# Forget-gate logits moved into the first key unit, x tiles 1 to 3 loaded ahead of the first strip's second half, and warming products between

## The chip, the cores and the metric

One Trainium2 chip, 8 cores. Every core runs the same program on its own share of the queries; no core waits for another inside the program. The metric is the device time of the slowest core in microseconds (us). TensorE (PE) multiplies, ScalarE (ACT), VectorE (DVE) and GpSimd (POOL) do the elementwise work, and SyncE (SP) issues most DMAs.

## The reference

The reference is a one-layer decoder on 512 tokens of width 1024:

```python
h = x @ w_in[l]
fq, fk, fv, ff, dq, dk, dv, cq, ck, cv = jnp.split(h, split_points, axis=-1)
fox_out = fox_attention(heads(fq, FOX_HEADS), heads(fk, FOX_HEADS), heads(fv, FOX_HEADS), ff, b_f[l])
...
mix = jnp.concatenate([fox_out, diff_out, dil_out], axis=2).reshape(B, S, MIX_W) @ w_o[l]
x = layer_norm(ALPHA * x + mix, ln1_g[l], ln1_b[l])
x = layer_norm(ALPHA * x + memory_cross_attention(x, mem, w_mq[l], w_mkv[l], w_mo[l]), ln2_g[l], ln2_b[l])
x = layer_norm(ALPHA * x + conv_glu_ffn(x, w_up[l], conv_w[l], conv_b[l], w_down[l]), ln3_g[l], ln3_b[l])
```

What the change touches is `ff`: four columns of `w_in`, one for each forget head. Their logits, `x @ w_in[:, ff]`, go through a log-sigmoid and a running sum over the 512 tokens, and the sums are a bias on the forget heads' scores:

```python
log_f = jax.nn.log_sigmoid(f_logit.astype(jnp.float32) + b_f.astype(jnp.float32))
c = jnp.cumsum(log_f, axis=1).transpose(0, 2, 1)
s = jnp.where(causal, s + cb[..., :, None] - c[..., None, :], NEG_INF)
```

## The kernel before

**Tiling.** Each core computes keys and values of all 512 tokens, and queries of its own 66. The weights come from one long tensor, `stream`, cut into strips of 128x1024 values (512 KB); one strip is one "unit". x, transposed, lies in 8 tiles of 128x512 (256 KB each, `x_raw[:, k]`). To multiply in full precision, every operand is cut in two: a rounded high part (`w_hi`, `x_hi`) and the rest (`w_lo`, `x_lo`). A product is then three: high by high, high by low, low by high. ACT rounds (`round_first_half`, `round_second_half`, `round_tokens`, later `round_strip`), and DVE or POOL subtracts (`low_first_half`, `low_second_half`, `low_tokens`, `split_low`).

**Order.** Units 0 to 3 are keys, 4 to 7 values, 8 to 15 queries, and so on through the output projection, the memory attention and the feed-forward. A key unit is 8 steps over x tile k, three products of 128x128 by 128x512 each, and it holds one PSUM bank. In unit 0 step k waits for `x_lo` of tile k (`x_lo_done`), step 0 also for the low part of the strip's first half and step 4 for that of its second half. Units 0 and 1 are split by DVE, units 2 to 7 by POOL. All engines run their programs in the order written, so nothing overtakes.

**Loads.** SP issues the first half of unit 0, x tile 0, the second half of unit 0, x tiles 1 to 7, unit 1 in two halves, unit 2, `cols` (the parameters, among them the gate columns of `w_in`), units 3 and 4, `tables`, and then the rest. The ring holds 13 strips; a load into a used slot waits until its strip has been split.

**Forget gates.** DVE clears `gate_w`, copies the gate columns out of `cols` into its high part and subtracts for the low part, after it is done with all x tiles and unit 1. `forget_logits(t, k)` multiplies this tile with `x_hi` (t = 0) during unit 2 and with `x_lo` (t = 1) during unit 3: one product more in each step of those two units, 16 in all, into bank 4. DVE reads that bank only behind the low part of the fourth key tile (`low_keys`).

**POOL.** It runs `split_low(2)`, a bias made of `tables` (`make_bias(0)`), `split_low(3)`, `make_bias(1)`, and `split_low(4)` to `split_low(7)`. So the low part of unit 3 stands behind the landing of `tables`.

**Warm-up.** Before unit 0 PE multiplies the identity by itself nine times (`warm_up(WARM_START)`); each shows as two matmul records. Their result is not used.

Of the kernel before, what the change touches and what calls it, by code (L numbers as in the profile page):

```python
# [29 lines left out]
P = 128  # L30
# [39 lines left out]
COL_DIFF_G = COL_GATE_W + KT * FOX  # L70
# [10 lines left out]
WARM_START, WARM_NORMS = 9, (5, 9)  # L81
# [201 lines left out]
def build_layer(nc, stream, x_window, x_query, mem_rows, mem_cols, params, tables, last_norm, gate_sums, out):  # L283
# [8 lines left out]
    with ctx:  # L292
# [351 lines left out]
        def _(pe):  # L644
# [9 lines left out]

            def key_value_unit(n, half, between=None):
# [5 lines left out]
                if kind == "k":  # L661
# [4 lines left out]
                    for k in range(4 * half, 4 * half + 4):  # L666
                        if n <= 1 and k == 0:
                            pe.wait_ge(first_half_lo[n], 1)
                        if n <= 1 and k == KT // 2:
# [4 lines left out]
                        for t, (w, x) in enumerate([(hi, x_hi), (hi, x_lo), (lo, x_hi)]):
                            mm = pe.matmul(ps[:, bank, :], w[:, rows], x[:, k, :], start=(k == 0 and t == 0),  # L675
                                           stop=(k == KT - 1 and t == 2))
                        if n in (2, 3):
                            forget_logits(n - 2, k)
# [450 lines left out]
        def _(act):  # L1129
# [307 lines left out]
        def _(vec):  # L1437
# [435 lines left out]
def build_program(nc):  # L1873
# [8 lines left out]
    params = given("params", [P, N_COLS])  # L1882
    tables = given("tables", [NQ, 3, SEQ])
# [3 lines left out]
    build_layer(nc, stream, x_window, x_query, mem_rows, mem_cols, params, tables, last_norm, gate_sums, out)  # L1887
# [35 lines left out]
def lay_out_params(a, core):  # L1923
# [70 lines left out]
```

## Time and profile before

| | us |
|---|---|
| median of 3 runs | 323.58 (323.58 to 341.94) |
| the profiled execution's own time | 323.64 |
| its span, slowest core (core 3) | 321.7 |
| spans of the eight cores | 319.5 to 321.7 |

The span is the time from the first to the last instruction of a core; the execution's own time is 1.94 us longer than the span of its slowest core. PE is busy in 96% of the span, DVE in 64%, ACT in 53% and POOL in 7%. Times in rows count from the start of the core's span. A row of the timeline ends, in brackets, with the idle time before it and what ended that.

### The profile page before, as it was taken

What the parts mean: (1) busy time and instruction counts of PE and PEld (TensorE: products, weight loads), DVE (VectorE), ACT (ScalarE), POOL (GpSimd) and SP (SyncE); (2) the same over time, 40 slices, a digit from 0 to 9 for tenths busy, and PEclk for the clock granted to TensorE, in tenths of its full rate; (3) what the DMA queues carried; (4) which work ended last, traced back from release to release, by engine and by line L of the source; (5) the groups of instructions that cost most, each with busy time, mean ns of one, the idle gap of its engine ahead of it and who ended that gap; (6) DMA issues with size and microseconds to landing.
All of it is one profiled execution on the core that took longest, in us unless ns stands there. A gap on an engine that the chain in (4) does not pass through costs nothing.

```text
span 321.7 us, 4770 instructions; the slowest of 8 cores (319.5 to 321.7 us)
## 1 busy us (share of the span) xinstructions
PE 307.5 (96%) x1725; PEld 211.1 (66%) x1725; DVE 205.8 (64%) x422; ACT 171.7 (53%) x311; POOL 24.0 (7%) x21
## 2 busy tenths in 40 slices
PE   6799999999999999998999999999899999999991
PEld 5587787766767777666359999876565555555530
DVE  2661153695969658796213446799699999778243
ACT  3553222485455455561115557564599977767240
POOL 0038920500000000000000000000000000000000
PEclk9599999999999999999999999999999999999998
DMA  6899975289200031358999990799999999999801
GB/s 170 310 297 357 317 283 181 96 252 313 91 0 0 2 130 68 130 202 255 293 333 331 344 323 15 235 312 339 354 313 353 309 320 335 352 336 323 302 3 33
DMA packets 21158, 74.91 MB, mean 233 GB/s; under 512 B 2373, under 2 KB 2501, under 8 KB 20813
## 3 DMA queue, kind: packets, MB, share of 16 engines
q1 hardware_dynamic: 20538, 71.30, 67.0%
q10 hardware_dynamic: 597, 3.30, 3.5%
q8 instruction: 14, 0.23, 0.3%
q14 instruction: 9, 0.07, 0.1%
HBM read 74.32 MB, written 0.27 MB: 232 GB/s over the span
## 4 chain that ended last, share of the span: by engine, by line
PE 88%; DVE 5%; DMA 3%; issue 2%; ACT 1%; SPq 1%; DVEq 0%; ACTq 0%
PE ps L1067 19%; PE ps L675 13%; PE ps L693 11%; PE ps L736 10%; PE ps L1096 6%; PE ps L939 4%; PE ps L867 4%; PE ps L999 3%; DMA x_raw<-x_window 3%; PE ps L774 2%; PE ps L983 2%; PE ps L950 2%; PE ps L789 2%; PE ps L814 2%; PE ps L650 1%
## 5 line engine op out<-in xcount | busy, mean ns | idle before, releaser
L1142 ACT ACTIVATE w_hi<-ring 128x1024 fp32r<-128x1024 f32 x51 | 53.5, 1061 | 34.1 <-PE ps L675 10.9
L1459 DVE TENSOR_TENSOR w_lo<-ring,w_hi 128x1024 fp32r<-128x1024 f32 x45 | 55.1, 1243 | 10.8 <-ACT w_hi L1142 10.4
L675 PE MATMUL ps<-x_hi,w_hi 128*128 128x512 f32 x64 | 27.2, 426 | 3.7 <-DVE x_lo L1477 3.6
L675 PE MATMUL ps<-x_hi,w_lo 128*128 128x512 f32 x64 | 26.1, 407 | 0.0
L675 PE MATMUL ps<-x_lo,w_hi 128*128 128x512 f32 x64 | 26.0, 406 | 0.0
L693 PE MATMUL ps<-w_hi,x_hi 128*128 128x512 f32 x64 | 25.9, 405 | 0.0
L693 PE MATMUL ps<-w_hi,x_lo 128*128 128x512 f32 x64 | 25.0, 391 | 0.0
L693 PE MATMUL ps<-w_lo,x_hi 128*128 128x512 f32 x64 | 25.0, 391 | 0.0
L1219 ACT ACTIVATE prob_rows<-prob_rows,neg_max 66x512 f32<-66x512 f32 x20 | 14.3, 717 | 13.7 <-DVE neg_max L1581 13.7
L1510 DVE TENSOR_TENSOR k_lo<-ps,k_hi 128x512 fp32r<-128x512 f32 x8 | 5.5, 692 | 23.4 <-ACT k_hi L1148 23.4
L1392 ACT ACTIVATE bias_rows<-ps,cols 128x64 f32<-128x64 f32 x44 | 15.0, 402 | 9.1 <-PE ps L1076 9.0
L675 PEld LDWEIGHTS ps<-x_hi,w_hi 128*128 128x128 f32 x64 | 12.7, 198 | 10.0 <-issue 3.5
L1067 PE MATMUL ps<-w_hi,in_hi 128*66 128x512 f32 x44 | 17.8, 404 | 0.4 <-ACT in_hi L1287 0.4
L1581 DVE CUSTOM_DVE_ANT_0 prob_rows<-ps,bias_rows 66x512 f32<-66x512 f32 x20 | 13.0, 684 | 7.5 <-issue 7.2
L1067 PE MATMUL ps<-w_hi,in_lo 128*66 128x512 f32 x44 | 17.3, 393 | 0.0
L1067 PE MATMUL ps<-w_lo,in_hi 128*66 128x512 f32 x44 | 17.3, 393 | 0.0
L614 POOL TENSOR_TENSOR w_lo<-ring,w_hi 128x1024 fp32r<-128x1024 f32 x6 | 14.3, 2400 | 18.4 <-ACT w_hi L1142 18.4
L693 PEld LDWEIGHTS ps<-w_hi,x_hi 128*128 128x128 f32 x64 | 12.0, 188 | 4.9 <-issue 2.5
L1459 DVE TENSOR_TENSOR w_lo_more<-ring,w_hi_more 128x1024 fp32r<-128x1024 f32 x11 | 13.4, 1220 | 2.3 <-ACT w_hi_more L1142 2.3
L1812 DVE SCALAR_TENSOR_TENSOR bias_rows<-ps,cols,bias_rows 128x64 f32<-128x64 f32 x44 | 10.4, 279 | 7.1 <-ACT bias_rows L1392 7.1
L867 PE MATMUL ps<-ring,tab_rows 128*68 128x512 f32 x32 | 14.2, 594 | 0.5 <-DVE tab_rows L1700 0.5
L1459 DVE TENSOR_TENSOR w_lo_last<-ring,w_hi_last 128x1024 fp32r<-128x1024 f32 x11 | 13.3, 1220 | 2.1 <-ACT w_hi_last L1142 2.1
(246 smaller groups left out, 664.5 us busy)
## 6 DMA issues: line engine op xcount, KB each, us to landing
ring<-stream SPq DMA_DIRECT2D x97, 512.0 KB, 11.9
extra<-stream SPq DMA_DIRECT2D x19, 512.0 KB, 13.6
prob_rows<-stream SPq DMA_DIRECT2D x6, 512.0 KB, 14.5
forget_rows<-stream SPq DMA_DIRECT2D x6, 512.0 KB, 14.7
x_raw<-x_window SPq DMA_DIRECT2D x8, 256.0 KB, 8.1
ring<-stream SPq DMA_DIRECT2D x4, 256.0 KB, 7.6
mem_t<-mem_cols ACTq DMA_DIRECT2D x1, 1024.0 KB, 12.2
mem_tok<-mem_rows ACTq DMA_DIRECT2D x1, 1024.0 KB, 16.2
```

What stands on the lines that cost most here:

```text
L614: pool.tensor_tensor(part(False, n), slot(u), part(True, n).bitcast(F32), ALU.subtract).then_inc(part_lo_pool, 1)
L675: mm = pe.matmul(ps[:, bank, :], w[:, rows], x[:, k, :], start=(k == 0 and t == 0), stop=(k == KT - 1 and t == 2))
L693: mm = pe.matmul(ps[:, tok, :], x[:, 2 * q + k, ts], w[:, cs], start=(q == 0 and k == 0 and t == 0), stop=(q == 3 and k == 1 and t == 2))
L736: mm = pe.matmul(ps[0:width, banks[h], :], x[:, n, 0:width], w[:, cs], start=(n == 0 and t == 0 and fresh), stop=(n == KT - 1 and t == 2))
L867: mm = pe.matmul(ps[0:NX, MQ_BANKS[h], :], x1[:, n, :], slot(u)[:, 512 * h:512 * (h + 1)], start=(n == 0), stop=(n == KT - 1))
L1067: mm = pe.matmul(ps[0:NQ, UP_BANKS[i % 2], :], x[:, k, 0:NQ], w[:, cs], start=(k == 0 and t == 0), stop=(k == KT - 1 and t == 2))
L1096: mm = pe.matmul(ps[OWN * h:OWN * (h + 1), DOWN_BANK, :], gated[:, i, :], slot(u)[:, 512 * h:512 * (h + 1)], start=False, stop=(i == FT - ...
L1142: act.activation(part(True, n), slot(u), ACT.Copy).then_inc(part_hi, 1)
L1219: act.activation(row, row, ACT.Exp, bias=neg_max[:, m:m + 1], scale=-1.0, accum_out=den[:, m:m + 1]).then_inc(exp_done, 1)
L1392: ins = act.activation(conv[:, i % 2, j, :], ps[:, UP_T_BANKS[g][i % 2], j % 2 * NQ + HALO:(j % 2 + 1) * NQ], ACT.Identity, bias=col(COL_C ...
L1459: vec.tensor_tensor(part(False, n), slot(u), part(True, n).bitcast(F32), ALU.subtract)\
L1581: vec.tensor_tensor_reduce(prob[:, m % 4, :], ps[0:NQ, S_BANK[m], :], bias[:, s % 4, :], -1.0, BIG, ALU.add, ALU.min, neg_max[:, m:m + 1]) ...
```

## The change

PE now runs `forget_logits(0, k)` and `forget_logits(1, k)` behind the three products of step k of unit 0, and units 2 and 3 have none. The warm-up has 11 products in place of 9; 4 more stand behind step 0 of unit 0, and 6 behind step 3. The gate columns leave `cols` for a tensor of their own, `gate_cols` (128 rows of 128 bytes), which ACT loads first of all on its own queue. DVE clears `gate_w` at the start, and makes its two parts behind `x_lo` of tile 0. x tiles 1 to 3 are loaded, rounded and subtracted ahead of unit 0's second half. The number of products by `gate_w` stays 16.

```diff
-COL_DIFF_G = COL_GATE_W + KT * FOX
+COL_DIFF_G = COL_GATE_W
...
-WARM_START, WARM_NORMS = 9, (5, 9)
+WARM_START, WARM_GAPS, WARM_NORMS = 11, {0: 4, 3: 6}, (5, 9)
...
+        gate_raw = sb("gate_raw", [P, KT * FOX])
...
             load_first_half(0)
             load_tokens(0)
+            for k in range(1, KT // 2):
+                load_tokens(k)
             load_second_half(0)
-            for k in range(1, KT):
+            for k in range(KT // 2, KT):
                 load_tokens(k)
...
+            def warm_up(times):
+                for _ in range(times):
+                    pe.matmul(ps[:, 7, 0:P], ident[:, :], ident[:, :], start=True, stop=True)
...
-                        if n in (2, 3):
-                            forget_logits(n - 2, k)
+                        if n == 0:
+                            forget_logits(0, k)
+                            forget_logits(1, k)
+                            warm_up(WARM_GAPS.get(k, 0))
...
+            act.dma_start(gate_raw[:, :], gate_cols).then_inc(gates_loaded, 16)
             act.preload_act_table_set("natural_log_exp_and_others")
...
             round_first_half(0)
             round_tokens(0)
+            for k in range(1, KT // 2):
+                round_tokens(k)
             round_second_half(0)
-            for k in range(1, KT):
+            for k in range(KT // 2, KT):
                 round_tokens(k)
...
+            vec.memset(gate_w[:, :, :].bitcast(F32), 0.0).then_inc(gate_w_split, 1)
...
+            def split_gates():
...
+                given = gate_raw[:, :].rearrange("p (k h) -> p k h", k=KT)
+                vec.wait_ge(gates_loaded, 16)
+                vec.wait_ge(gate_w_split, 1)
+                vec.tensor_copy(gate_w[:, :, 0:FOX], given).then_inc(gate_w_split, 1)
+                vec.wait_ge(gate_w_split, 2)
+                vec.tensor_tensor(gate_w[:, :, GATE_LO:], given, gate_w[:, :, 0:FOX].bitcast(F32), ALU.subtract)\
+                   .then_inc(gate_w_split, 1)
...
             low_first_half(0)
             low_tokens(0)
+            split_gates()
+            for k in range(1, KT // 2):
+                low_tokens(k)
             low_second_half(0)
-            for k in range(1, KT):
+            for k in range(KT // 2, KT):
                 low_tokens(k)
...
-            given = col(COL_GATE_W, KT * FOX).rearrange("p (k h) -> p k h", k=KT)
-            vec.memset(gate_w[:, :, :].bitcast(F32), 0.0).then_inc(gate_w_split, 1)
-            vec.wait_ge(gate_w_split, 1)
-            vec.tensor_copy(gate_w[:, :, 0:FOX], given).then_inc(gate_w_split, 1)
```

**PE, unit 0, before** (each row is an instruction, or so many in a row; `ident` is the identity of the warm-up, and the first row of gates stands behind step 0 of unit 2):

```order
L701 MATMUL ps<-ident 128x128 x9
L675 MATMUL ps<-x_hi,w_hi 128x512
L675 MATMUL ps<-x_lo,w_hi 128x512
L675 MATMUL ps<-x_hi,w_lo 128x512
...
L650 MATMUL ps<-x_hi,gate_w 36x512
```

**PE, unit 0, of the change** (the warm-up, step 0, and behind step 3 the six products):

```order
L661 MATMUL ps<-ident 128x128 x11
L683 MATMUL ps<-x_hi,w_hi 128x512
L683 MATMUL ps<-x_lo,w_hi 128x512
L683 MATMUL ps<-x_hi,w_lo 128x512
L654 MATMUL ps<-x_hi,gate_w 36x512
L654 MATMUL ps<-x_lo,gate_w 36x512
L661 MATMUL ps<-ident 128x128 x4
...
L661 MATMUL ps<-ident 128x128 x6
```

Every step of unit 0 now has five products for three, and those of units 2 and 3 have three for four.

**DVE, first strip and x tiles, before** (L1467 and L1472 are the halves of a strip, L1477 the x tiles):

```order
L1467 TENSOR_TENSOR w_lo<-ring,w_hi 128x512
L1477 TENSOR_TENSOR x_lo<-x_raw,x_hi 128x512
L1472 TENSOR_TENSOR w_lo<-ring,w_hi 128x512
L1477 TENSOR_TENSOR x_lo<-x_raw,x_hi 128x512 x7
...
L1491 MEMSET gate_w 128x288
L1493 CAST gate_w<-cols 128x8x4
L1495 TENSOR_TENSOR gate_w<-cols,gate_w 128x8x4
```

**DVE, the same stretch, of the change:**

```order
L1477 TENSOR_TENSOR w_lo<-ring,w_hi 128x512
L1487 TENSOR_TENSOR x_lo<-x_raw,x_hi 128x512
L1497 CAST gate_w<-gate_raw 128x8x4
L1499 TENSOR_TENSOR gate_w<-gate_raw,gate_w 128x8x4
L1487 TENSOR_TENSOR x_lo<-x_raw,x_hi 128x512 x3
L1482 TENSOR_TENSOR w_lo<-ring,w_hi 128x512
L1487 TENSOR_TENSOR x_lo<-x_raw,x_hi 128x512 x4
```

The gate columns' two operations, behind a wait for their DMA, now stand between x tiles 0 and 1, and three x tiles stand ahead of the second half.

## Rows read from the trace of the kernel before

**Rows 1.** The page: chain that ended last, share of the span by engine.
```profile
PE 88%; DVE 5%; DMA 3%; issue 2%; ACT 1%; SPq 1%; DVEq 0%; ACTq 0%
```
**Rows 2.** Cores: us from first to last instruction, mean granted clock.
```profile
core 3: 321.7 us, clock 0.987
core 4: 321.6 us, clock 0.988
core 5: 319.5 us, clock 0.988
```
**Rows 3.** Chain of waits in order of time, core 3: start us, us, what.
```profile
3.54 9.43 DMA x_raw<-x_window
...
150.18 1.11 PE ps L701 x10
```
**Rows 4.** Timeline of PE, core 3: start us, us, engine, line, operation.
```profile
1.52 4.21 PE L701 MATMUL ps<-ident 128*128 128x128 f32 x18 [1.52 <-POOL ident L606]
...
10.03 0.80 PE L675 MATMUL ps<-x_hi,w_hi 128*128 128x512 f32 x1 [2.55 <-DVE x_lo L1477]
...
14.48 0.77 PE L675 MATMUL ps<-x_hi,w_hi 128*128 128x512 f32 x1 [0.25 <-DVE x_lo L1477]
...
18.12 0.39 PE L675 MATMUL ps<-x_hi,w_hi 128*128 128x512 f32 x1
...
23.56 0.39 PE L675 MATMUL ps<-x_hi,w_hi 128*128 128x512 f32 x1
...
38.42 0.40 PE L693 MATMUL ps<-w_hi,x_hi 128*128 128x512 f32 x1
```
**Rows 5.** Stretches, core 3: busy by engine, then PEclk, DMA share, GB/s.
```profile
11.00:12.00 1.00, 1.00 (x4) 0.76 (x3) 0.25 (x1) 0.00 (x0) 0.00 (x0) 0.50 0.55 197
...
17.00:18.00 1.00, 1.00 (x6) 0.83 (x5) 0.69 (x1) 0.01 (x1) 0.00 (x0) 1.00 0.93 316
```
**Rows 6.** Timeline of ACT, core 3: the first halves, then x tiles 4 to 7.
```profile
3.89 0.63 ACT L1162 ACTIVATE w_hi<-ring 128x512 fp32r<-128x512 f32 x1 [1.87 <-DMA ring<-stream]
...
7.33 0.63 ACT L1166 ACTIVATE w_hi<-ring 128x512 fp32r<-128x512 f32 x1 [1.66 <-DMA ring<-stream]
8.62 1.91 ACT L1170 ACTIVATE x_hi<-x_raw 128x512 fp32r<-128x512 f32 x3 [0.66 <-DMA x_raw<-x_window]
12.99 2.61 ACT L1170 ACTIVATE x_hi<-x_raw 128x512 fp32r<-128x512 f32 x4 [2.46 <-DMA x_raw<-x_window]
```
**Rows 7.** Timeline of DVE, core 3.
```profile
5.71 0.69 DVE L1477 TENSOR_TENSOR x_lo<-x_raw,x_hi 128x512 fp32r<-128x512 f32 x1 [0.46 <-ACT x_hi L1170]
...
19.16 0.18 DVE L1493 CAST gate_w<-cols 128x32 fp32r<-128x32 f32 x1
19.38 2.27 DVE L1495 TENSOR_TENSOR gate_w<-cols,gate_w 128x32 fp32r<-128x32 f32 x1
```
**Rows 8.** Timeline of DVE, core 1: the same subtraction.
```profile
20.75 0.19 DVE L1495 TENSOR_TENSOR gate_w<-cols,gate_w 128x32 fp32r<-128x32 f32 x1
```
**Rows 9.** Timeline of POOL, core 3: split of unit 2, bias, split of unit 3.
```profile
19.18 2.41 POOL L614 TENSOR_TENSOR w_lo<-ring,w_hi 128x1024 fp32r<-128x1024 f32 x1 [17.71 <-ACT w_hi L1142]
...
27.31 2.40 POOL L614 TENSOR_TENSOR w_lo<-ring,w_hi 128x1024 fp32r<-128x1024 f32 x1
```
**Rows 10.** Timeline of POOL, core 4: bias behind its tables, split of unit 3.
```profile
26.19 0.61 POOL L631 TENSOR_SCALAR bias_rows<-tab_rows 66x512 f32<-66x512 f32 x1 [4.94 <-DMA tab_rows<-tables]
...
28.13 2.40 POOL L614 TENSOR_TENSOR w_lo<-ring,w_hi 128x1024 fp32r<-128x1024 f32 x1
```
**Rows 11.** Timeline of PE, core 4: first products of units 3 and 4.
```profile
30.58 0.50 PE L675 MATMUL ps<-x_hi,w_hi 128*128 128x512 f32 x1 [0.23 <-POOL w_lo L614]
...
38.11 0.40 PE L693 MATMUL ps<-w_hi,x_hi 128*128 128x512 f32 x1
```
**Rows 12.** Timeline of PE, core 5: first product of unit 4.
```profile
36.09 0.40 PE L693 MATMUL ps<-w_hi,x_hi 128*128 128x512 f32 x1
```
**Rows 13.** DMA issues: tile, engine, KB, us from issue to landing.
```profile
cols<-params SPq DMA_DIRECT2D x1, 226.5 KB, 10.5
```

More of the change, by code:

```diff
@@ L280, in last_before, with build_layer @@
     return max((j for j in range(n) if banks[j] == banks[n]), default=None)
-def build_layer(nc, stream, x_window, x_query, mem_rows, mem_cols, params, tables, last_norm, gate_sums, out):
+def build_layer(nc, stream, x_window, x_query, mem_rows, mem_cols, params, gate_cols, tables, last_norm, gate_sums, out):
     ctx = ExitStack()
@@ L409, in build_layer @@
         cols_loaded = sem("cols_loaded")
+        gates_loaded = sem("gates_loaded")
         tables_loaded = sem("tables_loaded")
@@ L697, in key_value_unit @@
                     mm.then_inc(split_used, 1)
-            def warm_up(times):
-                for _ in range(times):
-                    pe.matmul(ps[:, 7, 0:P], ident[:, :], ident[:, :], start=True, stop=True)
             def whole_unit(n):
@@ L1489, in _ @@
             vec.wait_ge(cols_loaded, 16)
-            given = col(COL_GATE_W, KT * FOX).rearrange("p (k h) -> p k h", k=KT)
-            vec.memset(gate_w[:, :, :].bitcast(F32), 0.0).then_inc(gate_w_split, 1)
-            vec.wait_ge(gate_w_split, 1)
-            vec.tensor_copy(gate_w[:, :, 0:FOX], given).then_inc(gate_w_split, 1)
-            vec.wait_ge(gate_w_split, 2)
-            vec.tensor_tensor(gate_w[:, :, GATE_LO:], given, gate_w[:, :, 0:FOX].bitcast(F32), ALU.subtract)\
-               .then_inc(gate_w_split, 1)
             w = HD // 2
@@ L1882, in build_program @@
     params = given("params", [P, N_COLS])
+    gate_cols = given("gate_cols", [P, KT * FOX])
     tables = given("tables", [NQ, 3, SEQ])
@@ L1886, in build_program @@
     out = nc.dram_tensor("out", [OWN, D], F32, kind="ExternalOutput").ap()
-    build_layer(nc, stream, x_window, x_query, mem_rows, mem_cols, params, tables, last_norm, gate_sums, out)
+    build_layer(nc, stream, x_window, x_query, mem_rows, mem_cols, params, gate_cols, tables, last_norm, gate_sums, out)
 def lay_out_stream(a):
@@ L1938, in lay_out_params @@
     cols[:, COL_CONV_B:COL_CONV_B + 2 * FT] = by_turns(a["conv_b"][0])
-    ff = 3 * FOX_W
-    cols[:, COL_GATE_W:COL_GATE_W + KT * FOX] = a["w_in"][0][:, ff:ff + FOX].reshape(KT, P, FOX).transpose(1, 0, 2)\
-        .reshape(P, KT * FOX)
     cols[:, COL_DIFF_G] = np.concatenate([a["diff_norm_g"][0]] * 2)
@@ L1973 @@
     a = {name: np.asarray(v) for name, v in inputs.items()}
+    gates = a["w_in"][0][:, 3 * FOX_W:3 * FOX_W + FOX].reshape(KT, P, FOX).transpose(1, 0, 2)
     x_t = np.ascontiguousarray(a["x"][0].T)
@@ L1977 @@
         "stream": lay_out_stream(a),
+        "gate_cols": np.ascontiguousarray(gates).reshape(P, KT * FOX),
         "last_norm": np.repeat(np.stack([a["ln3_g"][0], a["ln3_b"][0]]).reshape(2, 2, D // 2).transpose(1, 0, 2), OWN, axis=0),
```

## The prediction

> **What bounds the kernel now.** I read the shares of the chain first: PE carries 88% of the span and is nearly always the engine that others wait for [rows 1]. So a microsecond is worth something where PE itself waits or does work that could be done while it waits. The chain in order of time says where that is: its first long piece is the DMA of an x tile, issued at 3.54 us and 9.43 us on its way [rows 3]. That is tile 4, which lands at 12.97 us; ACT rounds tiles 4 to 7 from 12.99 us in 2.61 us [rows 6], and PE starts step 4 at 14.48 us [rows 4].
>
> The timeline of PE on core 3 has the rest [rows 4]. The warm-up ends at 5.73 us, step 0 is short, and then PE stands idle for 2.55 us until step 1 at 10.03 us. By then the granted clock is 0.50, the lower level of 1.2 GHz [rows 5], and it is at 1.00 again from 17 us on. Unit 1 starts at 18.12 us, unit 2 at 23.56 us, unit 4 at 38.42 us. From 14.48 us on PE is without a gap.
>
> **The tail is rigid.** From the first product of unit 4 to the end it takes 321.7 - 38.42 = 283.3 us on core 3, 321.6 - 38.11 = 283.5 us on core 4 and 319.5 - 36.09 = 283.4 us on core 5 [rows 2, 4, 11, 12]. Core 5 starts unit 4 2.3 us ahead of core 3 and ends 2.2 us ahead. So what decides is when the latest core begins unit 4; I take 283.3 to 283.5 us for all that follows.
>
> **The two prices on PE.** At the upper clock 24 products take 23.56 - 18.12 = 5.44 us, 0.227 us each, and the 64 products of units 2 and 3 (48 of weights, 16 of gates) take 38.42 - 23.56 = 14.86 us, 0.232 us each [rows 4]. A warming product is 0.22 us at the upper clock (10 records, that is 5 products, in 1.11 us [rows 3]) and at the start 4.21 / 9 = 0.47 us [rows 4].
>
> **Removed.** 16 products of gates leave units 2 and 3: 14.86 - 2 x 5.44 = 3.98 us, all of it on the path that sets the end. The gate operations of DVE at 19 us go too; nothing on PE waited for them.
>
> **Added, core 3, step by step.**
> - *Warm-up of 11:* it ends at 5.73 + 2 x 0.43 = 6.6 us. Tile 0 is ready at 5.71 + 0.69 = 6.40 us [rows 7], so 0.2 us is lost and the gap of 0.8 us ahead of step 0 closes.
> - *Gates on DVE:* copy 0.18 us [rows 7], subtraction between 0.19 us [rows 8] and 2.27 us [rows 7]. The long one began while POOL was splitting unit 2, and ended with it at 21.6 us [rows 9]. At 6.4 us POOL is idle, so I take 0.19 us: gates are ready at about 6.9 us, ahead of the need at 6.6 + 3 x 0.23 = 7.3 us. At 2.27 us tile 1 would be ready at 9.6 us and all the work ahead of tile 4 would end at 14.6 us, 0.1 us too late; that is the other end.
> - *Tiles 1 to 3:* tile 1 moves up to where the second half landed, 7.3 us, from 8.6 us [rows 6]; with 1.4 us for rounding and subtracting it is ready at 8.7 us. Steps 0 to 3 are 20 products, 4.6 us, and 10 warming ones, 2.2 us. Step 0 with its four warming products runs from 6.6 to 8.7 us; steps 1 to 3 to 12.4 us at most, allowing for tile 2 at 10.0 us; the six to 13.7 us. All this is before tile 4 and costs nothing. Without that cover it would cost the 8 gate products and the 10 warming ones, 4.1 us.
> - *Second half:* it now lands about when tile 3 did, ahead of 12.97 us, is split by 12 us and is wanted at 14.48 us: nothing.
> - *Steps 4 to 7:* tile 4's place in SP's queue is the same, so step 4 still starts at 14.48 us. 20 products at 0.232 us end at 19.1 us, where unit 1 started at 18.12 us: 1.0 us later. This is the eight gate products, 1.9 us, less 0.9 us of products that ran at the lower clock before. The tiles come each 0.65 us and a step is 1.16 us, so PE isn't starved.
>
> Core 3: unit 1 at 19.1, unit 2 at 24.6, unit 3 at 30.0, unit 4 at 35.45 us, 3.0 us earlier than before.
>
> **What is late next.** Unit 3's low part is made by POOL, behind the bias that waits for `tables`: ready at 27.31 + 2.40 = 29.71 us on core 3 [rows 9], just ahead of the 30.0 us. On core 4 `tables` end POOL's wait only at 26.19 us and the low part is ready at 28.13 + 2.40 = 30.53 us [rows 10]. There PE waited for it already, 0.23 us, and began unit 3 at 30.58 us [rows 11]. The change does nothing for `tables`: the same bytes go ahead of them. So core 4 keeps its 30.58 us, and gains only the eight gate products of unit 3: unit 4 starts at 30.58 + 5.44 = 36.0 us in place of 38.11 us, 2.1 us earlier. It becomes the slowest core, at 36.0 + 283.5 = 319.5 us. POOL's split of unit 4 comes behind another bias and split, 28.13 - 26.19 + 2.40 = 4.3 us after unit 3's, at 34.9 us, and is in time for 36.0 us.
>
> **The sum.** 321.7 - 319.5 = 2.2 us less span. The profiled execution took 323.64 us, 1.94 us over its span; 319.5 + 1.94 = 321.4 us. The median shown is 323.58 us, the same within 0.1 us, so I forecast **321.4 us**, 0.7% less.
>
> **Where pages speak against it.** At 10.03 us the trace shows PE at half clock after 2.55 us idle [rows 4, 5]; in the changed kernel my largest gap is 0.8 us, ahead of step 4, so I keep the upper clock. The Trainium skill, "TensorE: Matmul & The Clock Gate", section "HAM oscillation — how this bites in real kernels", says that PE falls back to half rate when the DMA wait between groups of products is long beside the work in a group. By that rule the 20 products of steps 4 to 7 would start slow, which is the first rival below; the trace agrees with it for the gap of 2.55 us. A second one: the Trainium skill, "DMA: Bandwidth & Descriptors", section "Specifications", asks for transfers of at least 512 bytes, else the engine reads, modifies and writes. The new load has rows of 128 bytes, so by it `gate_cols` could be late; that is the second rival.
>
> **The rivals.**
> 1. *PE is at the lower clock when tile 4 comes.* If it falls in the wait for tile 1 and recovers as on core 3, where it worked from 10.03 us and was at 1.00 from 17 us at the latest [rows 4, 5], say 6.5 us later, steps 1 to 3 take 15 x 0.427 = 6.4 us, to 15.1 us, the six 1.3 us and steps 4 to 7 4.6 us: unit 1 at 21.0 us, unit 4 at 37.3 us, 1.1 us gained in place of 3.0 us: **322.5 us**. Against: work is dense from 1.5 us on.
> 2. *The gates are late (the one that ends slower).* DVE waits for `gate_cols` ahead of tile 1, so every later tile and both halves queue behind it, and PE behind them. `cols` took 10.5 us to land [rows 13]. Issued at about 0.8 us that is 11.3 us: gates at 11.8, tile 1 at 12.4 us, and PE, idle since 7.3 us, at half clock until about 18 us. Two gate products and four warming ones take it to 14.3 us, steps 1 to 3 to 19.5, the six to 20.8, steps 4 to 7 to 25.4 us. Unit 1 may start 3.98 us later than 18.12 us before the change loses, so this is 3.3 us too late: **326.9 us**. It turns when the landing is later than about 8 us. Against: `cols` stood behind eleven transfers, while the new load is first on ACT's own queue; SP's first, sixteen times as large, landed by 3.9 us [rows 6].
> 3. *POOL binds harder.* If `tables` land 1 us later on some core than the latest did here, that passes on whole: **322.4 us**.
> 4. *POOL doesn't bind.* With `tables` 0.6 us earlier on core 4, what PE does alone decides: 35.5 + 283.4 + 1.94 = **320.8 us**.
>
> **How the numbers follow.** My forecast with its own spread (321.0 to 321.9 us) 0.50; POOL not binding, down to 320.2 us, 0.15; POOL harder or the clock lower on one core, up to 323.3 us, 0.25; late gates or a loss of another kind, above the time before, 0.08; more gain than 3.4 us 0.02. The range 320.2 to 323.3 us leaves out about 1 in 10. A difference of under 2% (6.5 us) is what a measurement of this kernel can hardly tell from none. Even all 3.98 us are 1.2%, and the late gates cost 1.0%: within 2% 0.97, faster 0.01, slower 0.02.
>
> **What would show each step.** Gates' subtraction on DVE near 7 us and about 0.2 us long; the granted clock 1.00 from 7 to 20 us; step 4 at about 14.5 us on core 3 and unit 1 one microsecond later than before; 24 products in unit 2 and unit 3 in 5.44 us each; on the slowest core an idle PE just ahead of unit 3 with POOL's `w_lo` as its end; 283.3 to 283.5 us behind unit 4's first product. I'd be wrong if tile 4 landed at another time, if that tail moved, or if DVE waited for `gate_cols`.

## The result and the profile after

| | before | changed |
|---|---|---|
| median of 15 runs | 323.79 us (322.97 to 343.65) | 322.06 us (320.67 to 342.32) |
| ratio, with its 95% interval | | 0.9951 [0.9934, 0.9968] |
| the profiled execution and its slowest span | 323.64, 321.7 us | 320.67, 318.9 us |

The changed kernel is 0.5% faster; the forecast was 321.4 us, from 320.2 to 323.3 us. Run once more as a control beside e5, e6 and e8 (`e0`), it took 322.39 us, ratio 0.9972 [0.9947, 0.9997].

Under 1 us the ratios don't tell two kernels apart, so I also use what each run lists for its 8 cores: the mean span of the four cores of a die, and the span of the slowest of the four. Only a die whose four cores were all granted a clock above 0.96 counts as a sample, since in some executions of every kernel one die or both run at a lower clock and take some 20 us or more longer, in all those of e1 and e3 and in six of eight of e4, which therefore have no ratio. The experiments ran in three series, each on a chip of its own with the kernel before beside it: e1 to e4; e0, e5, e6 and e8; e9 to e12. The last column is how much sooner than the kernel before of its own series a kernel ends; across series only this column should be compared. With the standard error behind:

| kernel | samples | mean core | slowest of four | sooner than its own before: mean core, slowest |
|---|---|---|---|---|
| before (beside e1 to e4) | 21 | 320.39 ± 0.07 | 321.14 ± 0.12 | |
| before (beside e0, e5, e6, e8) | 53 | 320.46 ± 0.04 | 321.36 ± 0.09 | |
| before (beside e9 to e12) | 32 | 320.61 ± 0.08 | 321.70 ± 0.17 | |
| changed (the comparison above) | 28 | 318.88 ± 0.09 | 319.80 ± 0.19 | not listed |
| changed, again (e0) | 23 | 319.03 ± 0.09 | 320.12 ± 0.22 | 1.4 ± 0.1, 1.2 ± 0.2 |
| e1: gates in units 2 and 3 | 7 | 320.39 ± 0.08 | 321.21 ± 0.15 | 0.0 ± 0.1, -0.1 ± 0.2 |
| e9: the same | 24 | 320.44 ± 0.08 | 321.83 ± 0.21 | 0.2 ± 0.1, -0.1 ± 0.3 |
| e2: no warming between | 17 | 318.71 ± 0.07 | 320.25 ± 0.17 | 1.7 ± 0.1, 0.9 ± 0.2 |
| e3: POOL's tables later | 8 | 318.79 ± 0.13 | 320.06 ± 0.35 | 1.6 ± 0.1, 1.1 ± 0.4 |
| e10: the same | 12 | 318.75 ± 0.11 | 319.48 ± 0.17 | 1.9 ± 0.1, 2.2 ± 0.2 |
| e4: old order of tiles | 10 | 319.11 ± 0.05 | 319.71 ± 0.19 | 1.3 ± 0.1, 1.4 ± 0.2 |
| e5: gate sums early | 23 | 318.74 ± 0.08 | 319.67 ± 0.19 | 1.7 ± 0.1, 1.7 ± 0.2 |
| e6: e3 and e5 together | 20 | 318.40 ± 0.11 | 318.97 ± 0.23 | 2.1 ± 0.1, 2.4 ± 0.2 |
| e8: gates late | 4 | 326.89 ± 0.32 | 327.95 ± 0.45 | -6.4 ± 0.3, -6.6 ± 0.5 |
| e11: e6 without warming between | 12 | 317.90 ± 0.11 | 318.91 ± 0.26 | 2.7 ± 0.1, 2.8 ± 0.3 |
| e12: e6, unit 1's half ahead | 12 | 317.69 ± 0.14 | 318.47 ± 0.42 | 2.9 ± 0.2, 3.2 ± 0.5 |

The spans of the eight cores in the profiled execution of the changed kernel, against 319.5 to 321.7 us before [rows 2]:

```profile
core 2: 318.8 us, clock 0.992
...
core 5: 318.9 us, clock 0.993
```

The timeline of PE on core 5, the slowest (start, duration, engine, line, operation, count, idle time before):

```profile
1.53 5.06 PE L661 MATMUL ps<-ident 128*128 128x128 f32 x22 [1.53 <-POOL ident L610]
6.51 0.71 PE L683 MATMUL ps<-x_hi,w_hi 128*128 128x512 f32 x1
7.53 0.40 PE L654 MATMUL ps<-x_hi,gate_w 128*36 128x512 f32 x1
8.00 1.05 PE L661 MATMUL ps<-ident 128*128 128x128 f32 x8
9.00 0.50 PE L683 MATMUL ps<-x_hi,w_hi 128*128 128x512 f32 x1
...
12.58 1.50 PE L661 MATMUL ps<-ident 128*128 128x128 f32 x12
13.84 0.47 PE L683 MATMUL ps<-x_hi,w_hi 128*128 128x512 f32 x1
...
18.55 0.39 PE L683 MATMUL ps<-x_hi,w_hi 128*128 128x512 f32 x1
...
23.99 0.39 PE L683 MATMUL ps<-x_hi,w_hi 128*128 128x512 f32 x1
...
29.43 0.39 PE L683 MATMUL ps<-x_hi,w_hi 128*128 128x512 f32 x1
...
34.87 0.39 PE L703 MATMUL ps<-w_hi,x_hi 128*128 128x512 f32 x1
```

The 11 warming products end at 6.59 us and step 0 is there at once. There is no idle time in brackets from then on to unit 4: 4 warming products stand at 8.00 us, 6 at 12.58 us, step 4 starts at 13.84 us. Units 1, 2 and 3 start at 18.55, 23.99 and 29.43 us, 5.44 us apart, and unit 4 at 34.87 us; before it was 36.09 to 38.42 us [rows 4, 11, 12]. The clock on this core, by windows (PE busy, PEld, DVE, ACT, POOL, clock, DMA share, GB/s):

```profile
11.00:12.00 1.00, 1.00 (x6) 0.74 (x5) 0.69 (x1) 0.23 (x1) 0.00 (x0) 1.00 0.70 250
17.00:18.00 1.00, 1.00 (x6) 0.72 (x5) 0.00 (x0) 0.74 (x1) 0.00 (x0) 1.00 0.93 359
```

It is 1.00 in both, where the first had 0.50 before [rows 5]. The gates, on ACT's queue and on DVE:

```profile
0.73 0.41 ACTq L1162 DMA_DIRECT2D gate_raw<-gate_cols  x1
6.28 0.17 DVE L1497 CAST gate_w<-gate_raw 128x32 fp32r<-128x32 f32 x1
6.49 0.19 DVE L1499 TENSOR_TENSOR gate_w<-gate_raw,gate_w 128x32 fp32r<-128x32 f32 x1
```

No wait ends at the copy: the load had landed 3.8 us after its issue. The subtraction takes 0.19 us.

So far it went as forecast. But 318.9 - 34.87 = 284.0 us, not 283.3 to 283.5 us. The piece that is new in the chain of waits of core 5, and PE behind it:

```profile
59.25 2.35 DVE w_lo L1469
61.65 0.45 PE L742 MATMUL ps<-w_hi,x_hi 128*66 128x512 f32 x1 [0.42 <-DVE w_lo L1469]
```

The same subtraction takes 1.24 us on average over 45 of them. Here it ran beside POOL, which was making the forget biases (timeline of POOL on core 5):

```profile
56.39 0.69 POOL L630 TENSOR_SCALAR bias_rows<-tab_rows,forget_q 66x512 f32<-66x512 f32 x1 [16.46 <-DMA forget_rows<-gate_sums]
...
58.43 0.70 POOL L630 TENSOR_SCALAR bias_rows<-tab_rows,forget_q 66x512 f32<-66x512 f32 x1
59.22 1.30 POOL L633 TENSOR_TENSOR bias_rows<-bias_rows,forget_rows 66x512 f32<-66x512 f32 x1
60.60 1.15 POOL L646 TENSOR_SCALAR scaled_ident<-ident 128x128 f32<-128x128 f32 x1
```

The two take turns on this core: POOL's operation of 59.22 us ended at 60.52 us, and DVE's of 59.25 us lasted that long and 1.08 us more, to 61.60 us; POOL's next was at work from 60.60 us and done at 61.75 us, just behind DVE. The Trainium skill, "SBUF — State Buffer", section "Who interferes with whom", has the rule: a DVE instruction with two SBUF inputs and a GpSimd one that reads SBUF share a port under an exclusive lock, so that the second stands still until the first is through. The trace agrees, with 2.35 us for 1.24 us.

The same shows over the 16 cores of the two profiled executions of this kernel (the one above and e0). Where POOL's last forget bias was done before DVE began these splits, or at most 0.6 us later, the stretch from unit 4 on took 283.1 to 283.3 us (eight cores); where it was done 1.1 to 5.5 us later, 283.7 to 284.9 us (the other eight).

In the kernel before (core 3) the same work of POOL came at about the same time of the clock, while the query units' splits on DVE came 3.6 us later:

```profile
55.63 0.69 POOL L626 TENSOR_SCALAR bias_rows<-tab_rows,forget_q 66x512 f32<-66x512 f32 x1 [13.65 <-DMA forget_rows<-gate_sums]
...
60.79 0.30 POOL L642 TENSOR_SCALAR scaled_ident<-ident 128x128 f32<-128x128 f32 x1
62.85 4.63 DVE L1459 TENSOR_TENSOR w_lo<-ring,w_hi 128x1024 fp32r<-128x1024 f32 x4 [0.78 <-ACT w_hi L1142]
```

POOL was through at 61.1 us and DVE's splits began at 62.85 us, four in 4.63 us. Now PE and DVE are earlier and POOL is not: it waits for `forget_rows`, the gate sums written to memory and read back to all partitions. ACT's queue shows that round trip, before (core 3) and after (core 5); the sums lie in memory that the trace calls `prob_rows`:

```profile
46.23 0.49 ACTq L1195 DMA_DIRECT2D gate_sums<-prob_rows  x1
49.80 0.30 ACTq L1197 DMA_DIRECT2D forget_rows<-gate_sums  x1
```

```profile
43.80 0.48 ACTq L1204 DMA_DIRECT2D gate_sums<-prob_rows  x1
48.75 0.30 ACTq L1206 DMA_DIRECT2D forget_rows<-gate_sums  x1
```

The write is issued 2.4 us earlier, the read 1.05 us, and the rows arrive at 56.39 us in place of 55.63 us, 0.8 us later: 12.6 us for the round trip, and 9.4 us before. Over the eight cores it took 9.05 to 10.2 us before and 9.8 to 12.7 us in the changed kernel; why it is longer is not shown.

### The profile page after: what moved, and what is told of

Same layout as the page of the kernel before. It is cut to its first block, busy times and chain, and to the rows that moved or that the text cites. A ratio compares the mean times of both kernels' runs of the same rounds, so it can differ in the third digit from the quotient of the medians.

```text
span 318.9 us, 4820 instructions; the slowest of 8 cores (317.7 to 318.9 us)
## 1 busy us (share of the span) xinstructions
PE 307.8 (97%) x1749; PEld 212.5 (67%) x1749; DVE 204.4 (64%) x422; ACT 171.6 (54%) x311; POOL 23.8 (7%) x21
## 4 chain that ended last, share of the span: by engine, by line
PE 91%; DVE 5%; issue 2%; ACT 1%; POOL 0%; DVEq 0%; POOLq 0%; ACTq 0%
PE ps L1073 20%; PE ps L683 14%; PE ps L703 11%; PE ps L742 9%; PE ps L1102 6%; PE ps L945 5%; PE ps L873 4%; PE ps L1005 4%; PE ps L661 3%; PE ps L780 2%; PE ps L989 2%; PE ps L956 2%; PE ps L795 2%; PE ps L820 2%; PE ps L654 1%
## 5 line engine op out<-in xcount | busy, mean ns | idle before, releaser
L683 PE MATMUL ps<-x_hi,w_hi 128*128 128x512 f32 x64 | 26.2, 410 | 0.1
L683 PE MATMUL ps<-x_hi,w_lo 128*128 128x512 f32 x64 | 25.0, 391 | 0.0
L683 PE MATMUL ps<-x_lo,w_hi 128*128 128x512 f32 x64 | 25.0, 391 | 0.0
L1401 ACT ACTIVATE bias_rows<-ps,cols 128x64 f32<-128x64 f32 x44 | 15.1, 405 | 10.2 <-PE ps L1082 10.1
L1469 DVE TENSOR_TENSOR w_lo_more<-ring,w_hi_more 128x1024 fp32r<-128x1024 f32 x11 | 13.4, 1218 | 2.4 <-ACT w_hi_more L1148 2.4
## 6 DMA issues: line engine op xcount, KB each, us to landing
extra<-stream SPq DMA_DIRECT2D x19, 512.0 KB, 13.4
prob_rows<-stream SPq DMA_DIRECT2D x6, 512.0 KB, 13.4
```

The costliest lines, as they stand in the source:

```text
L1401: ins = act.activation(conv[:, i % 2, j, :], ps[:, UP_T_BANKS[g][i % 2], j % 2 * NQ + HALO:(j % 2 + 1) * NQ], ACT.Identity, bias=col(COL_C ...
L1469: vec.tensor_tensor(part(False, n), slot(u), part(True, n).bitcast(F32), ALU.subtract)\
```

## The experiments

All are edits of the changed kernel unless said otherwise.

**e1 and e9, gates back in units 2 and 3.**

```diff
+                        if n in (2, 3):
+                            forget_logits(n - 2, k)
...
-                            forget_logits(0, k)
-                            forget_logits(1, k)
```

> The changed kernel with its gate products put back into units 2 and 3; warming products and x order stay. My theory (the gain is the 16 products that leave a full PE, less eight that come behind tile 4): units 2 and 3 take 14.9 us together again in place of 10.9, and steps 4 to 7 are 12 products, so unit 1 starts 1 to 1.5 us sooner than in the changed kernel and unit 4 about 2.5 us later, near 37.5 us. Against before about 0.9 us are left on the late cores, from steps 4 to 7 at the upper clock: ratio to before 0.997 to 0.999. Rival (the gain comes from the clock and the loads, not from where the gates stand): ratio 0.995 or less, as the changed kernel.

> The changed kernel with its gate products put back behind units 2 and 3, fillers and tile order kept (the kernel e1 a second time, for a ratio that the first runs did not give). Theory: the gain of the change is the 16 products taken out of units 2 and 3, so without that it falls back to the kernel before: unit 1 at 15.5-17 us, units 2 and 3 14.7 us together, unit 4 at 35.5-38.5 as before, ratio 0.997-1.001, some 2 us above the control of the changed kernel (0.997). Rival (the fillers and the tile order carry the gain): 0.994-0.996. Rival (they cost something without the gates in unit 0): 1.002 or more.

e1 gave no ratio; e9 took 324.31 us, ratio 1.0001 [0.9976, 1.0026], as its theory said. The whole gain is gone, though the warming products, the order of the tiles and the early gates on DVE are all there. Against its own before the mean core gains 0.2 us, where the control gains 1.4 us: 1.3 ± 0.1 us. In the profile of e9 unit 4 starts at 36.2 to 39.2 us again. Here POOL's split of unit 3 does hold up PE, on core 3:

```profile
26.19 0.62 POOL L635 TENSOR_SCALAR bias_rows<-tab_rows 66x512 f32<-66x512 f32 x1 [5.53 <-DMA tab_rows<-tables]
28.14 2.37 POOL L618 TENSOR_TENSOR w_lo<-ring,w_hi 128x1024 fp32r<-128x1024 f32 x1
30.57 0.50 PE L683 MATMUL ps<-x_hi,w_hi 128*128 128x512 f32 x1 [1.24 <-POOL w_lo L618]
```

**e2, no warming between, 9 at the start.**

```diff
-WARM_START, WARM_GAPS, WARM_NORMS = 11, {0: 4, 3: 6}, (5, 9)
+WARM_START, WARM_GAPS, WARM_NORMS = 9, {}, (5, 9)
```

> The changed kernel with a warm-up of 9 and no warming products between. Theory A (the warming products hold the clock): on some of the eight cores the granted clock is 0.50 for a stretch between 7 and 16 us, and unit 1 starts 1 to 2 us later there; the slowest core's unit 4 is 1 us or more later, ratio to before about 0.998. Theory B (the gate products keep PE busy enough): the clock is 1.00 on nearly all cores, and cores whose tile 4 is early start step 4 up to 1.4 us sooner, ratio to before 0.993 to 0.995.

Ratio 0.9977 [0.9958, 0.9997]. This fits theory A's number, but the control with its warming products has 0.9972, so the ratio doesn't decide. Against its own before, the slowest of four gains 0.9 ± 0.2 us (control 1.2 ± 0.2 us) and the mean core 1.7 ± 0.1 us (control 1.4 ± 0.1 us). The clock does fall on core 7, the slowest, which starts unit 4 only at 37.52 us:

```profile
14.91 0.47 PE L683 MATMUL ps<-x_hi,w_hi 128*128 128x512 f32 x1 [2.61 <-DVE x_lo L1487]
...
16.24 0.63 PE L683 MATMUL ps<-x_hi,w_hi 128*128 128x512 f32 x1
```

After 2.61 us idle the products start at 0.39 us and go to 0.63 us within 1.3 us; the granted clock is 0.50 from 16 to 19 us. The length of the gap alone doesn't decide: core 3 of the same execution idled 2.45 us and stayed at 1.00,

```profile
9.62 0.50 PE L683 MATMUL ps<-x_hi,w_hi 128*128 128x512 f32 x1 [2.45 <-DVE x_lo L1487]
9.96 0.39 PE L683 MATMUL ps<-x_lo,w_hi 128*128 128x512 f32 x1
```

while core 7 of e9 fell to 0.50 behind 1.85 us. On cores whose tile 4 is early, step 4 begins sooner without the six. What the warming saves on the one kind it costs on the other: for the slowest core no difference is clear of the noise.

**e3 and e10, POOL's biases of `tables` behind its splits of units 4 and 5.**

```diff
-                if n < 4:
-                    make_bias(n - 2)
+                if n in (4, 5):
+                    make_bias(n - 4)
```

> The changed kernel with POOL's first two biases moved behind its splits of units 4 and 5, so that unit 3's low part doesn't wait for the tables. Theory A (in some executions the tables land late on some core and that core ends 1 to 3 us behind the others): the cores' spans no longer reach over about 319.5 us, and the ratio to before is 0.991 to 0.993 in place of 0.995. Theory B (POOL does not bind once PE is only 3 us earlier, as in the profile of the changed kernel, where its low part was ready before PE came): the ratio stays at 0.995 and single cores still end at 320 to 322 us.

> The changed kernel with POOL's biases of norms 0 and 1 moved behind its splits of units 4 and 5 (e3 a second time, for a ratio). Theory that POOL's split of unit 3 binds in part of the executions and cores: the split ends at 22-24 us instead of 28-30, unit 4 at 34.2-35.5 on every core, but the query stages still lose 0.3-1.8 us on some cores to the collision of POOL's forget biases with the splits there, so the ratio is 0.994-0.997, 0.1-0.7 us better than the changed kernel. If POOL's split is free already, no difference to the changed kernel (0.995-0.997). If the moved tables hinder DVE in units 4 to 7, the tails grow from 283.1-284 to over 284.5 and it is slower than the changed kernel.

e3 gave no ratio; e10 took 321.36 us, ratio 0.9908 [0.9878, 0.9939], better than expected, but in another series than the control. By the slowest of four, each against its own before, e10 gains 1.0 ± 0.3 us more than the control and e3, the same kernel, 0.2 ± 0.4 us less; with their samples together it is 0.5 ± 0.3 us, and 0.3 ± 0.1 us for the mean core. Theory A of e3 wanted no core above about 319.5 us; single cores reach 322.0 us, and core 7 of its profile, which starts unit 4 at 35.46 us, needs 285.0 us more. So the collision stays. It shows how far it goes on the slowest core of e10 (319.4 us; POOL, then DVE):

```profile
59.73 2.71 POOL L630 TENSOR_SCALAR bias_rows<-tab_rows,forget_q 66x512 f32<-66x512 f32 x1
62.52 2.14 POOL L633 TENSOR_TENSOR bias_rows<-bias_rows,forget_rows 66x512 f32<-66x512 f32 x1
64.75 1.15 POOL L646 TENSOR_SCALAR scaled_ident<-ident 128x128 f32<-128x128 f32 x1
```

```profile
59.23 6.51 DVE L1469 TENSOR_TENSOR w_lo<-ring,w_hi 128x1024 fp32r<-128x1024 f32 x4 [0.78 <-ACT w_hi L1148]
```

Both sides are lengthened: 2.71 for 0.69 us, 2.14 for 1.29 us, 1.15 for 0.30 us on POOL, and on DVE four splits in 6.51 us for 4.63 us. This core starts unit 4 at 34.85 us and needs 284.6 us more.

**e4, the second half ahead of tiles 1 to 3, as before the change** (the loops over tiles 1 to 3 join those over 4 to 7 again, for SP, ACT and DVE).

> The changed kernel with the second half of the first strip ahead of x tiles 1 to 3 again, on SP, ACT and DVE. Theory A (the order only fills PE's wait): step 1 starts 0.7 to 1.3 us later, the work ahead of tile 4 ends about 1 us later, near 14.7 us in place of 13.8 us, and unit 4 starts 0 to 1 us later on a core: ratio to before 0.995 to 0.998. Theory B (the longer wait for tile 1 lets the clock fall): 0.50 between 9 and 15 us on some cores, unit 1 past 20 us there and a ratio of 0.998 or more.

No ratio. Against its own before the slowest of four gains 1.4 ± 0.2 us and the mean core 1.3 ± 0.1 us, the control 1.2 ± 0.2 and 1.4 ± 0.1 us: the order of the loads makes no difference that is clear of the noise. No core of its profile has the stretch at half clock of theory B.

**e5, gate sums early.** The logits are finished on DVE and ACT right behind unit 0, and the write and read of the sums are issued between the roundings of the key units:

```diff
+                if n == 1:
+                    act.wait_ge(gate_vec, 4)
+                    act.dma_start(gate_sums, fg[:, 2, :]).then_inc(gates_stored, 16)
+                if n == 2:
+                    act.wait_ge(gates_stored, 16)
```

> The changed kernel with the forget chain (DVE's four row operations, ACT's exp and log, the store and the load of the sums) moved up to where the logits are ready, behind unit 0, from where it stood behind the fourth key tile. Theory C (the part of the forecast gain that is missing is lost in the query units: POOL's forget biases wait for the sums' round trip over DMA and, with PE 3 us ahead, run beside DVE's splits for the query units, which take up to twice as long): the sums land near 40 us, POOL's forget biases run at 46 to 51 us, PE has no gap of 0.2 to 0.6 us between 60 and 73 us on any core, the stretch behind unit 4's first product is 283.1 to 283.5 us on every undisturbed core, and the slowest core of an undisturbed die ends 0.5 to 1 us sooner than in the changed kernel; ratio to before 0.992 to 0.993. Theory A (what is missing is POOL waiting for the tables ahead of unit 3): no change of the mean, ratio 0.995.

Ratio 0.9956 [0.993, 0.9981], where theory C said 0.992 to 0.993 and theory A 0.995: by the time alone, theory C missed. What it said of the trace came true. The forget biases run from 46.3 us on the earliest core to 53.2 us on the latest (said: 46 to 51 us), and the collision is gone from PE's way; core 5 (POOL, DVE):

```profile
53.33 0.30 POOL L646 TENSOR_SCALAR scaled_ident<-ident 128x128 f32<-128x128 f32 x1
60.08 7.11 DVE L1471 TENSOR_TENSOR w_lo<-ring,w_hi 128x1024 fp32r<-128x1024 f32 x6 [0.78 <-ACT w_hi L1148]
```

Six splits in 7.11 us, and all eight cores need 283.1 to 283.3 us from unit 4 on. The slowest of four moves only from 320.12 to 319.67 us, by 0.4 ± 0.3 us, and the mean core gains 0.3 ± 0.1 us. In the profiled execution POOL's split of unit 3 holds up three cores by 0.24 to 0.43 us, as the prediction had it for core 4, among them the slowest, core 5 (319.0 us):

```profile
30.13 0.50 PE L683 MATMUL ps<-x_hi,w_hi 128*128 128x512 f32 x1 [0.24 <-POOL w_lo L618]
```

**e6, e3 and e5 together.**

> The edit of the early forget chain and that of POOL's first two biases behind the splits of units 4 and 5, together. Theory C alone: as with the early chain, 0.992 to 0.993. With theory A too: another 0.3 to 0.8 us, ratio 0.990 to 0.992, and no core of an undisturbed die above 319.5 us. Against: POOL's two table biases now end at 34 to 36 us beside DVE's work on keys, which has slack.

320.71 us, ratio 0.9934 [0.9906, 0.9961], where 0.990 to 0.992 was said for both losses together. Each against its own before, the mean core gains 0.6 ± 0.1 us over the control, where e5 alone gains 0.3 ± 0.1 and e3 with e10 0.3 ± 0.1 us: the two add up. The slowest of four gains 1.2 ± 0.3 us, where e5 gains 0.4 ± 0.3 and e3 with e10 0.5 ± 0.3 us: only both together are clear of the noise, and that they give more than their sum is not shown (0.2 ± 0.4 us). All eight cores need 283.1 to 283.5 us from unit 4 on. What is left is the spread of the start: the slowest, core 4 (319.4 us), waits for tile 4 and starts unit 4 at 36.24 us:

```profile
15.20 0.47 PE L683 MATMUL ps<-x_hi,w_hi 128*128 128x512 f32 x1 [1.20 <-DVE x_lo L1489]
```

**e0, the changed kernel again.**

> The changed kernel itself once more, beside the others on the same chip: ratio 0.993 to 0.997; in some executions a core shows PE gaps of 0.2 to 0.6 us between 61 and 73 us and ends 0.5 to 1.8 us later than its unit 4 alone would give.

Told above. Its slowest core, core 2 (320.7 us), starts unit 4 at 35.83 us and needs 284.9 us:

```profile
66.89 0.45 PE L742 MATMUL ps<-w_hi,x_hi 128*66 128x512 f32 x1 [0.53 <-DVE w_lo L1469]
72.12 0.47 PE L755 MATMUL ps<-ident,prob_rows 66*128 66x66 f32 x4 [0.61 <-DVE prob_rows L1561]
```

**e8, the gates late:** their load goes from ACT's queue to SP's, behind tile 7.

> The changed kernel with the gate columns loaded by SP behind x tile 7 in place of first on ACT's queue: the second rival made real, with the gates landing at about 14 us. By its arithmetic (deciding point 8 us, all DVE work behind tile 0 queued, PE at the lower clock meanwhile) unit 1 starts near 27 us and the kernel ends about 8 us later than the changed kernel and 6 us later than before, ratio 1.015 to 1.025. If DVE's queue is not the path, the loss is only what the two gate products of step 0 wait, and unit 1 starts before 22 us.

330.4 us over two runs, ratio 1.0219 [1.0181, 1.0257], in the range expected, and unit 1 starts at 25.2 to 29.6 us where near 27 us was said. Core 5, DVE and PE:

```profile
14.61 0.18 DVE L1497 CAST gate_w<-gate_raw 128x32 fp32r<-128x32 f32 x1 [8.54 <-DMA gate_raw<-gate_cols]
15.07 0.64 PE L655 MATMUL ps<-x_hi,gate_w 128*36 128x512 f32 x1 [7.43 <-DVE gate_w L1499]
```

PE idles 7.43 us and comes back at the lower clock (0.64 us a product). This is the second rival's mechanism: it is real, and the early place on ACT's queue is what avoids it.

**e11, e6 without warming between** (the edit of e2).

> The version e6 (tables later and gate sums early) with 9 products of warm-up, as before the change, and no fillers in the gaps: what the warming products are worth once the other two losses are gone. Theory (clock): on cores whose tile 4 or weights come late the granted clock falls to half for 1-3.5 us, unit 4 there comes 0.5-2 us later, mean of the slowest cores 0.5-1 us above e6, ratio 0.995-0.997 against 0.993 of e6. Rival (fillers cost as much as they save, since they hold step 4 back by 0.1-2.4 us where tile 4 is early): the same ratio as e6, 0.992-0.994.

320.79 us, ratio 0.9900 [0.9864, 0.9936]. Slowest of four 318.91 ± 0.26 against 318.97 ± 0.23 for e6, each against its own before 2.8 ± 0.3 and 2.4 ± 0.3 us: the rival is right, the warming products are worth nothing on the whole. On five of eight cores the products of step 0 and of most of step 1 take 0.63 us, as at the lower clock, for instance on core 4:

```profile
6.70 0.76 PE L683 MATMUL ps<-x_hi,w_hi 128*128 128x512 f32 x1 [0.96 <-DVE x_lo L1489]
10.24 0.63 PE L654 MATMUL ps<-x_hi,gate_w 128*36 128x512 f32 x1
11.00 0.39 PE L683 MATMUL ps<-x_hi,w_hi 128*128 128x512 f32 x1
```

The profile writes a granted clock of 1.00 for this stretch, as it does for the slow start of the warm-up itself, so that this is the clock is only inferred, from the 0.63 us. But this core starts unit 4 at 34.27 us, earlier than any core of e6 (34.61 to 36.24 us): it goes from step 3 to step 4 at once, without the six. The mean core is 0.5 ± 0.2 us better than e6 (0.7 ± 0.2 us with each against its own before).

**e12, e6 with the first half of unit 1 loaded and split ahead of unit 0's second half,** and its steps 0 to 3 run in the wait for tile 4.

```diff
-            for n in range(4):
+            for half in range(2):
+                key_value_unit(0, half)
+                key_value_unit(1, half)
+            for n in range(2, 4):
```

> The version e6 with the first half of unit 1's weights loaded and split ahead of the second half of unit 0's, and the 12 products of unit 1's steps 0 to 3 run by PE in the wait for tile 4 (with 3 fillers instead of 6 in the second gap). Theory: PE's wait of 1 to 2.5 us in front of step 4 is filled by 12 products x 0.232 = 2.8 us of real work, tile 4's transfer comes 0.7-0.8 us later since 0.25 MB go ahead of it, unit 2 starts 1-1.5 us sooner than in e6, unit 4 at 33-34, ratio 0.988-0.990. Rival (tile 4 and the weights of unit 0's second half come so much later that the wait only moves, or the clock falls in it): ratio 0.993 or more, unit 2 at 24 us or later. Rival (POOL's split of unit 2 or 3 binds instead): unit 2 sooner, unit 4 at 34.5-35.5 right behind POOL.

320.62 us (319.39 to 323.25), ratio 0.9899 [0.9854, 0.9944], as its theory said. The lowest of all, but not told apart from e11 or e10 of the same series (slowest of four 318.47 ± 0.42). Unit 2 starts at 22.8 to 23.7 us on seven cores and at 25.4 us on core 7 (e6: 23.7 to 25.4 us); earliest on core 6, whose span is 316.9 us, and unit 4 at 33.70 to 34.54 us on the seven where 33 to 34 us was said. On core 7 of the same execution tile 0 was late by 0.70 us behind the warm-up, the products of step 0 took 0.63 us, and the core ended last, at 319.7 us. The mean core, 317.69 us, is 0.7 ± 0.2 us better than e6 (0.9 ± 0.2 us with each against its own before). It also has three warming products fewer, and e11, which only drops warming products, is as much as 0.5 to 0.7 us better than e6: the half unit's own share is not shown.

## Why the prediction was right, and where it was not

**Removed products: right, and the net gain a little less.** Units 2 and 3 take 5.44 us each, so the 3.98 us are gone as worked out. Putting the 16 products back costs all the gain (e1, e9). Unit 4 starts 2.3 us earlier on the mean of the eight cores of the profiled execution. Of the 2.2 us forecast for the slowest core, the medians of the first comparison have 1.7 us; e0 and e9, each against its own before, differ by 1.4 ± 0.4 us for the slowest of four and 1.3 ± 0.1 us for the mean core.

**Warm-up, gates, clock: right.** End of the warm-up 6.6 us and, on core 5, 6.59 us; subtraction 0.19 us where the other end was 2.27 us [rows 7]; clock 1.00 at 11 and 17 us; steps 4 to 7 in 18.55 - 13.84 = 4.7 us for 4.6 us. The largest gap I expected was 0.8 us, and core 2 had one of 0.94 us ahead of step 4 (14.63 us) and kept its clock:

```profile
14.63 0.47 PE L683 MATMUL ps<-x_hi,w_hi 128*128 128x512 f32 x1 [0.94 <-DVE x_lo L1487]
17.00:18.00 1.00, 1.00 (x6) 0.64 (x5) 0.85 (x2) 0.34 (x2) 0.00 (x0) 1.00 1.05 382
```

So the first rival did not come about. The page's rule (the Trainium skill, "TensorE: Matmul & The Clock Gate", section "HAM oscillation — how this bites in real kernels") agrees with the trace where the wait was longer, 2.61 us on core 7 of e2, but not on core 3 of e2 with its 2.45 us. What the Trainium skill, "DMA: Bandwidth & Descriptors", section "Specifications", says of transfers under 512 bytes did not decide either: the 16 KB in rows of 128 bytes landed in 3.8 us, ahead of the need.

**"All this is before tile 4 and costs nothing": not so on every core.** I worked it on core 3, where tile 4 was late. On four cores of the changed kernel tile 4 was ready at about 12.0 us, while the eight gate products of steps 0 to 3 and ten warming ones kept PE until 13.4 to 14.4 us. e2 and e11 show the warming's part of it, 0.2 to 0.7 us of the mean core; in return it guards the cores whose tiles come late. For the slowest core it is not told apart from nothing.

**"Step 4 still starts at 14.48 us": on the core it was worked on, no.** Tile 4 came earlier there: core 3 started step 4 at 13.36 us without a wait, and unit 4 at 34.41 us, 1.0 us ahead of the 35.45 us. The latest was core 2, at 14.63 us. There the second half of the strip, which the sum had "split by 12 us", came late: ACT waited for it until 12.47 us, and went on to tile 4 without a pause behind it:

```profile
12.47 0.63 ACT L1173 ACTIVATE w_hi<-ring 128x512 fp32r<-128x512 f32 x1 [2.79 <-DMA ring<-stream]
13.12 2.67 ACT L1177 ACTIVATE x_hi<-x_raw 128x512 fp32r<-128x512 f32 x4
```

In e0 and e6 a core that waited for tile 4 was the last to begin unit 4 and the slowest (core 2 and core 4).

**"What is late next", POOL's split of unit 3: a real limit, but not in this execution.** `tables` ended POOL's wait at 25.38 us on core 2, the latest, not at 26.19 us [rows 10]; the split was ready at 29.73 us and PE wanted it at 30.22 us:

```profile
25.38 0.62 POOL L635 TENSOR_SCALAR bias_rows<-tab_rows 66x512 f32<-66x512 f32 x1 [4.04 <-DMA tab_rows<-tables]
30.22 0.39 PE L683 MATMUL ps<-x_hi,w_hi 128*128 128x512 f32 x1
```

So the profiled execution is the fourth rival's; e5's, whose edits leave POOL's place unchanged, is the forecast's, with PE waiting on three cores. `tables` ended POOL's wait at 23.92 to 25.38 us over the eight cores here and at up to 26.19 us in e9, and my 36.0 us for core 4 was one draw of it.

**"The tail is rigid": the step that failed.** It took 283.2 to 283.5 us on the eight cores before, whatever their start. With PE 2 to 3 us earlier, the query units' splits on DVE meet POOL's forget biases, whose time is set by the DMA round trip of the sums and did not move forward. The tail grew to 284.0 us on core 5, to 284.9 us in e0 and 284.6 us in e10. Moving the sums (e5) brings back 283.1 to 283.3 us on all cores, so the cause is shown for the tail. (e5 moves the row operations of DVE and ACT too; that it is POOL's biases which count, the rows of both engines side by side show.) Each against its own before, e6 against e10 and e3 prices it at 0.6 ± 0.3 us of the slowest of four and 0.3 ± 0.2 us of the mean core, e5 against e0 at 0.4 ± 0.3 and 0.3 ± 0.1 us: the time lost is known less well than the cause. That a DMA round trip or DVE's time beside POOL would come into the way was in none of my rivals; they all looked at the first 36 us.

**The time.** The latest core of the profiled execution started unit 4 at 35.66 us (core 2), not at 36.0 us, and ended at 318.8 us; the slowest, core 5, started at 34.87 us and lost the difference in its tail. So the span was 318.9 us where I said 319.5 us, and the execution, the fastest of the 15, 0.7 us under the forecast. The median, 322.06 us, is 0.7 us over it; 0.2 us of that is the kernel before, at 323.79 in place of 323.58 us. The rest is that of 15 executions in which, as the profiled ones show, start and tail vary by a microsecond and more between cores, and the slowest of eight counts. I left out one loss and took the other at the latest core of one execution; that 321.4 us lies between is in part the balance of these two, and so in part luck.

## What to carry to other kernels

When a change pulls the main engine forward, list everything that does not come forward with it, above all work that hangs on a DMA round trip, and see where it will now fall: a tail that was constant before is only constant while that order holds. A limit that rests on one DMA's landing should be a spread over cores and executions, not the one latest time. And where two losses each set the slowest of eight cores at random, taking away one may show no more than the noise: try both together before dropping either (for the slowest of four e5 0.4 ± 0.3, e3 with e10 0.5 ± 0.3, together 1.2 ± 0.3 us).

## What the runs showed of the hardware

- DVE's subtraction of two f32 tensors in SBUF and POOL's elementwise operations on f32 tensors in SBUF stop each other: 2.35 us for 1.24 us on DVE; 2.71, 2.14 and 1.15 us for 0.69, 1.29 and 0.30 us on POOL. In e5, with POOL out of the way, the splits are back at 1.19 us each. I had used this for the gates' subtraction (0.19 or 2.27 us) and not for the query units' splits.
- A write of 8 KB to memory and its read back, broadcast to 66 partitions, took 9.8 to 12.7 us from the first issue to the reader's start over the eight cores, and 9.05 to 10.2 us in the kernel before, both beside the stream of weights.
- Of PE's clock: 0.94 us idle in the midst of dense work left it at 1.00 (core 2), and so did 2.45 us in e2 (core 3), while 1.85 us in e9 (core 7) and 2.61 us in e2 (core 7) were followed by 0.50. 0.96 or 0.70 us right behind the warm-up (e11, core 4; e12, core 7) was followed by products of 0.63 us, as at the lower level, for 4.0 us and at least 2.3 us, but 1.53 us behind the warm-up of the changed kernel (core 6) by products of 0.40 us. So the length of a gap alone does not tell what follows.
